# Down product of a short last tile: the high and low parts of the activations in one stationary block, two matmuls per chunk instead of three

### What is the reference?

```python
xs = xf[tok]                                            # 8192 rows, sorted by expert
hgu = lax.ragged_dot(xs, w_gate_up, group_sizes) + b_gate_up[e_sorted]
gate = jnp.minimum(hgu[:, :D_FF], SWIGLU_LIMIT)
up = jnp.clip(hgu[:, D_FF:], -SWIGLU_LIMIT, SWIGLU_LIMIT)
act = (up + 1) * (gate * jax.nn.sigmoid(gate * SWIGLU_ALPHA))
y = lax.ragged_dot(act, w_down, group_sizes) + b_down[e_sorted]
y = y * gate_sorted[:, None].astype(y.dtype)
out = jnp.zeros((t, d), y.dtype).at[tok].add(y)
```

### What does the change do?

A slot whose last tile has at most 64 tokens (widths up to 192, 320 and 448) is told by a new column of the slot table. In it VectorE copies the low part of that tile's 64 columns beside the high part, into columns 64 to 127 of the same block; one stationary block then meets the high and the low weights, and the high rows and the low rows of the result come out in partitions 0 to 63 and 64 to 127. ScalarE scales both, and GpSimd adds them before the scatter, which sends 64 rows of this tile. The product low with low is computed too.

```diff
+HALF_WIDTHS = (192, 256, 320, 384, 448, SLOT)
...
+            def half_tile(s, dh, fp, j):
+
+                if fp == 0:
+                    pe.wait_ge(y_free, 2 * ST * s + (ST - j) * dh + OPEN)
+                    pe.wait_ge(tail_ready, 2 * s + 1)
+                if fp == DUNITS - 1:
+                    pe.wait_ge(tail_ready, 2 * s + 2)
+                for f in range(FU):
+                    for b in range(2):
+                        pe.matmul(psY[j][:], actT[:, 0, FU * fp + f, j * P:(j + 1) * P], wD[fp][:, b, f, :],
+                                  start=(fp == 0 and f == b == 0), stop=(fp == DUNITS - 1 and f == FU - 1 and b == 1))
+
             def down(s, dh, fp, kind):
...
                 with pe.If(kind > 2):
-                    down_tile(s, dh, fp, 3)
-                with pe.If(kind > 1):
-                    down_tile(s, dh, fp, 2)
-                down_tile(s, dh, fp, 1)
+                    with pe.If(kind == 5):
+                        half_tile(s, dh, fp, 3)
+                    with pe.If(kind > 5):
+                        down_tile(s, dh, fp, 3)
+                    with pe.If(kind == 3):
+                        half_tile(s, dh, fp, 2)
+                    with pe.If(kind > 3):
+                        down_tile(s, dh, fp, 2)
+                with pe.If(kind == 1):
+                    half_tile(s, dh, fp, 1)
+                with pe.If(kind > 1):
+                    down_tile(s, dh, fp, 1)
                 down_tile(s, dh, fp, 0).then_inc(down_done, 1)
...
+            def tail_low(s, width, kind, f0, f1):
+
+                def place(tail):
+                    if tail:
+                        c0 = tile_count(width) * P - P
+                        dve.wait_ge(act_lo, OPEN + NF * s + f1)
+                        v.tensor_copy(actT[:, 0, f0:f1, c0 + DH:c0 + P], actT[:, 1, f0:f1, c0:c0 + DH].bitcast(F32)
+                                      ).then_inc(tail_ready, 1)
+                    else:
+                        dve.sem_inc(tail_ready, 1)
+
+                with_tail(dve, kind, width, place)
...
+                tail_low(s, width, kind, 0, NF - 2)
                 for f in range(NF - 2, NF):
                     act_low(s, f, width)
+                tail_low(s, width, kind, NF - 2, NF)
...
+                    if tail:
+                        nc.scalar.mul(y[0:DH, last, :], psY[last][0:DH, :], share[0:DH, last:tiles])
+                        nc.scalar.mul(sig[dh][0:DH, :], psY[last][DH:P, :], share[DH:P, last:tiles]).then_inc(y_free, ST - last)
...
+                    if tail:
+                        g.tensor_tensor(y[0:DH, tiles - 1, :], y[0:DH, tiles - 1, :], sig[half][0:DH, :], ALU.add
+                                        ).then_inc(tail_added, 1)
+                        pool.wait_ge(tail_added, OPEN + 2 * s + half + 1)
...
+                        rows = slice(0, DH if tail and j == tiles - 1 else P)
```

More of the change, by code:

```diff
@@ L1137 @@
 TILE_WIDTHS = (256, 384, SLOT)
-EXPERT, PE_CLASS, TILE_CLASS, USED = range(4)
-ENTRY = 4
+HALF_WIDTHS = (192, 256, 320, 384, 448, SLOT)
+EXPERT, PE_CLASS, TILE_CLASS, HALF_CLASS, USED = range(5)
+ENTRY = 5
 def routing_stage(nc, io, scratch, keep):
@@ L1322, in _ @@
             v.tensor_copy(entry[:, USED:USED + 1], slot_end[:, E - 1:E])
-            for column, widths in ((PE_CLASS, PE_WIDTHS), (TILE_CLASS, TILE_WIDTHS)):
+            for column, widths in ((PE_CLASS, PE_WIDTHS), (TILE_CLASS, TILE_WIDTHS), (HALF_CLASS, HALF_WIDTHS)):
                 kind = entry[:, column:column + 1]
@@ L1383, in by_class @@
             by_class(eng, kind, widths[half:], body, first + half)
[L1386 to L1398, removed]
 def for_first_slot(eng, keep, body):
@@ L1428, in experts_stage @@
     OPEN, OPEN_DMA = 1, 16
+    SHARES = 16 * (ST + 1)
     ORDER = (("g", 2), ("g", 3), ("g", 4), ("g", 5), ("g", 6), ("g", 7), ("d", 0), ("d", 1),
@@ L1465, in experts_stage @@
         y_out = sem("y_out")
+        tail_ready, tail_added = sem("tail_ready"), sem("tail_added")
         dest_ready, pick_ready, share_in = sem("dest_ready"), sem("pick_ready"), sem("share_in")
@@ L1476, in use_of, with with_tail @@
             return KD + USES * s + n
+        def with_tail(eng, kind, width, body):
+            last = 2 * tile_count(width) - 3
+            with eng.If(kind == last):
+                body(True)
+            with eng.If(kind > last):
+                body(False)
         def per_bank(width):
@@ L1551, in gather @@
                         ).then_inc(x_in, 16 if j < tiles - 1 else 16 * (ST - tiles + 1))
[L1553 to L1573, removed]
+            def scatter(s, half, width, kind):
+                tiles = tile_count(width)
+                def send(tail):
+                    pool.wait_ge(y_free, OPEN + ST * (2 * s + half) + ST)
+                    if half == 0:
+                        pool.wait_ge(dest_ready, 2 * s + 2)
+                    if tail:
[3 more added lines that the diff above has]
+                    else:
+                        pool.sem_inc(tail_added, 1)
+                    pool.sem_inc(scatter_go, 1)
+                    for j in range(tiles):
+                        rows = slice(0, DH if tail and j == tiles - 1 else P)
+                        g.indirect_dma_start(
+                            out=scratch["h"].rearrange("r (h c) -> (r h) c", h=2),
+                            out_offset=bass.IndirectOffsetOnAxis(ap=dest[rows, j, half:half + 1], axis=0),
+                            in_=y[rows, j, :], in_offset=None, compute_op=ALU.add).then_inc(y_out, 16 if j < tiles - 1 else 16 * (ST - tiles + 1))
+                with_tail(pool, kind, width, send)
@@ new lines, in shares, with fetch @@
+            def shares(s, width, kind):
+                tiles = tile_count(width)
+                def fetch(tail):
+                    pool.wait_ge(pick_ready, s + 1)
+                    pool.sem_inc(share_go, 1)
+                    for j in range(tiles):
+                        rows = slice(0, DH if tail and j == tiles - 1 else P)
+                        g.indirect_dma_start(
+                            out=share[rows, j:j + 1], out_offset=None, in_=scratch["gates"],
+                            in_offset=bass.IndirectOffsetOnAxis(ap=pick[rows, j:j + 1], axis=0)
+                            ).then_inc(share_in, 16 if tail or j < tiles - 1 else SHARES - 16 * (tiles - 1))
+                    if tail:
+                        g.indirect_dma_start(
+                            out=share[DH:P, tiles - 1:tiles], out_offset=None, in_=scratch["gates"],
+                            in_offset=bass.IndirectOffsetOnAxis(ap=pick[0:DH, tiles - 1:tiles], axis=0)
+                            ).then_inc(share_in, SHARES - 16 * tiles)
+                with_tail(pool, kind, width, fetch)
@@ L1588, in first_half, with rest @@
                     activate(s, width, pair)
-            def rest(s, width):
+            def rest(s, width, kind):
                 activate(s, width, 2)
-                shares(s, tile_count(width))
+                shares(s, width, kind)
                 activate(s, width, 3)
                 for half in range(2):
-                    scatter(s, half, tile_count(width))
-            for opened in (swish_ready, act_ready):
+                    scatter(s, half, width, kind)
+            for opened in (swish_ready, act_ready, tail_added):
                 pool.sem_inc(opened, OPEN)
@@ L1600, in _ @@
             pool.dma_start(bgu[:], io["b_gate_up"]).then_inc(y_out, OPEN_DMA)
-            over_slots(pool, keep, (0, TILE_CLASS, TILE_WIDTHS, first_half),
-                       (1, TILE_CLASS, TILE_WIDTHS, lambda s, width: gather(s + 1, width)),
-                       (0, TILE_CLASS, TILE_WIDTHS, rest))
+            used = table_entry(pool, keep, 0, USED, NSLOTS)
+            with pool.Fori(0, NSLOTS) as s:
+                with pool.If(s < used):
+                    now, after = (table_entry(pool, keep, s + d, TILE_CLASS, len(TILE_WIDTHS)) for d in range(2))
+                    kind = table_entry(pool, keep, s, HALF_CLASS, len(HALF_WIDTHS))
+                    by_class(pool, now, TILE_WIDTHS, lambda width: first_half(s, width))
+                    by_class(pool, after, TILE_WIDTHS, lambda width: gather(s + 1, width))
+                    by_class(pool, now, TILE_WIDTHS, lambda width: rest(s, width, kind))
         @block.tensor
@@ L1668, in _ @@
                     by_class(pe, kind, PE_WIDTHS, lambda width: gate_up(s, width))
-                    tiles = table_entry(pe, keep, s, TILE_CLASS, len(TILE_WIDTHS))
+                    tiles = table_entry(pe, keep, s, HALF_CLASS, len(HALF_WIDTHS))
                     after = table_entry(pe, keep, s + 1, TILE_CLASS, len(TILE_WIDTHS))
@@ L1730, in sigmoid @@
                 act.wait_ge(swish_ready, OPEN + NF * s + (f - 1 if f > 1 else 0))
+                if f == 1:
+                    act.wait_ge(tail_added, OPEN + 2 * s)
```

(28 more changed lines are left out.)

### What does the profiler show before the change?

The page is one execution under the profiler, slowest core; times in us unless marked ns, Lnnn a source line. Parts: engine busy times, 40 slices in busy tenths (PEclk is TensorE's granted clock), DMA queues, the critical chain, the costliest instruction groups (busy, mean ns, idle before and its releaser), DMA issues. The chain is left out here.

```text
span 4224.3 us, 72896 instructions
## 1 busy us (share of the span) xinstructions
PE 3836.3 (91%) x21852; PEld 3343.9 (79%) x21853; DVE 2709.7 (64%) x5168; ACT 1870.7 (44%) x3501; POOL 1686.8 (40%) x1163
## 2 busy tenths in 40 slices
PE   7996989985994799999999999999999999999975
PEld 6785867774783798988988899888898989898861
DVE  7776546666996465766665566777667555557644
ACT  3222335553330345555463544565555434446533
POOL 0000133674552334534443444454454344445433
PEclk9998999997996899999999999999999999999985
DMA  3112112224440556666573656776667535657654
GB/s 121 50 40 88 45 34 59 62 76 145 156 155 30 169 166 188 210 194 188 170 230 113 187 166 176 222 212 192 192 179 233 153 115 161 171 152 222 188 132 149
DMA packets 474723, 621.93 MB, mean 147 GB/s; under 512 B 70017, under 2 KB 337026, under 8 KB 474338
## 3 DMA queue, kind: packets, MB, share of 16 engines
q1 hardware_dynamic: 420546, 495.09, 36.5%
q0 software_dynamic: 37664, 85.26, 9.9%
q10 hardware_dynamic: 16128, 38.15, 2.3%
HBM read 529.40 MB, written 89.03 MB: 146 GB/s over the span
## 5 line engine op out<-in xcount | busy, mean ns | idle before, releaser
L1636 PE MATMUL ex_ps_ring<-ex_xT,ex_wg 128*128 128x320 f32 (+5 forms) x4096 | 1202.3, 294 | 0.0
L1646 PE MATMUL ex_ps_y<-ex_wd,ex_actT 128*128 128x512 f32 x3888 | 951.7, 401 | 54.9 <-ACT ex_y L1745 36.5
L1634 PE MATMUL ex_ps_ring<-ex_xT,ex_wg 128*128 128x320 f32 (+2 forms) x3840 | 923.5, 326 | 11.0 <-issue 11.0
L1646 PEld LDWEIGHTS ex_ps_y<-ex_wd,ex_actT 128*128 128x128 f32 x3888 | 725.3, 190 | 231.3 <-ACT ex_y L1745 44.5
L1636 PEld LDWEIGHTS ex_ps_ring<-ex_xT,ex_wg 128*128 128x128 f32 x4096 | 774.8, 189 | 12.3
L1796 DVE TENSOR_TENSOR ex_wg<-ex_raw,ex_wg 128x1024 fp32r<-128x1024 f32 x516 | 653.5, 1267 | 163.8 <-ACT ex_wg L1688 96.2
L1634 PEld LDWEIGHTS ex_ps_ring<-ex_xT,ex_wg 128*128 128x128 f32 x3840 | 666.0, 188 | 35.3 <-issue 11.4
L1631 PE MATMUL ex_ps_ring<-ex_xT,ex_wg 128*128 128x384 f32 (+2 forms) x2176 | 683.1, 374 | 3.1 <-DVE ex_wg L1796 1.4
L1560 POOL DMA_INDIRECT hidden<-ex_y,ex_dest x162 | 269.0, 1660 | 887.8 <-ACT ex_y L1745 844.5
L1688 ACT CAST ex_wg<-ex_raw 128x1024 fp32r<-128x1024 f32 x384 | 401.1, 1045 | 351.7 <-PE ex_ps_ring L1636 351.6
L1583 POOL TENSOR_TENSOR ex_up<-ex_gate,ex_up 128x256 f32<-128x256 f32 (+2 forms) x256 | 414.5, 1621 | 283.4 <-DVE ex_up L1839 283.4
(11 more groups left out here) (269 smaller groups left out, 5238.0 us busy)
## 6 DMA issues: line engine op xcount, KB each, us to landing
ex_raw<-in_w_gate_up SPq DMA_DIRECT2D x258, 1024.0 KB, 5.4
ex_raw<-in_w_down SPq DMA_DIRECT2D x128, 1024.0 KB, 5.1
branches<-at_o ACTq DMA_DIRECT2D x48, 264.0 KB, 2.1
mi_rows<-branches SPq DMA_DIRECT2D x16, 792.0 KB, 6.1
at_v<-values SPq DMA_DIRECT2D x48, 256.0 KB, 3.1
ga_x<-in_x SPq DMA_DIRECT2D x16, 512.0 KB, 3.3
ro_x<-in_x SPq DMA_DIRECT2D x16, 512.0 KB, 3.3
mi_x<-in_x SPq DMA_DIRECT2D x16, 512.0 KB, 3.6
```

Source lines behind the costliest of these rows:

```text
L1634: pe.matmul(ring[i][:, 0:width], hi, xT[:, b, k, 0:width], start=(first and b == 0), stop=False)
L1636: ins = pe.matmul(ring[i][:, 0:width], lo, xT[:, 0, k, 0:width], start=False, stop=last)
L1646: ins = pe.matmul(psY[j][:], actT[:, a, FU * fp + f, j * P:(j + 1) * P], wD[fp][:, b, f, :], start=(fp == 0 and m == 0), stop=(fp == DUNIT ...
```

### How fast was the old version?

| | before |
|---|---|
| median of three runs | 4230.96 us |
| the profiled execution, its span | 4226.03 us, 4224.3 us |
| TensorE busy over the span | 3836.3 us (91%) |
| VectorE, ScalarE, GpSimd busy | 2709.7, 1870.7, 1686.8 us |
| mean granted TensorE clock | 0.954 |
| down product (L1646), all 3888 matmuls | 951.7 us, from 1471.8 to 4092.0 us |
| ScalarE's waits ahead of `copy_out` (L1745), 1470 to 4095 us | 316.3 us for TensorE (39 times), 116.9 us for the scatter's DMA (12 times) |
| GpSimd, product of two 128x512 float32 tiles (L1583) | 2142 ns |

### Faster or slower?

The edit cost 1.7% of the run time.

The changed kernel takes 4301.61 us (median of 4; 4296.5 to 4307.59) against 4232.05 us before: a ratio of 1.017, 95% interval 1.0157 to 1.0183. The profiled execution took 4307.59 us and its span is 4305.8 us. It is 70 us slower, where 4240 us had been forecast with a range that ended at 4272.

A forecast was written before the change was run, and what follows sets the result against it. TensorE was taken to bound the experts' stage. About 70 us less work, mostly given back, left 10 us gained; longer tail (16) and copies with branches (4) cost 20: 4231 - 10 + 20 = 4241, predicted 4240 us, range 4198 to 4272.

The forecast's parts named there:

- the copy stands behind the last bank and the last split of the weights: Start of the down product: the short tile comes first, and TensorE waits for VectorE's copy, some 0.45 us long.
- a wait of 2.8 us: Wide slot, start of down: TensorE ready at 2040.44, split ends at 2042.81, copy some 0.45 us, so it stands 2.8 us.
- this wait costs its own length and no more: Wide slot's down product: 2.8 us of standing plus 0.7 us for releasing the accumulator lose 3.5 of 3.9 us.
- a slot that was to gain 0.4 us: Slot of width 320: 3.5 of 3.9 us lost, so ten wide slots gain about 4 us.
- the late start of a slot of 192: Down starts near 2122 instead of 2116.20; this eats the 3.66 us wait between halves and leaves 3.1 us lost.
- 2 us for the scatter: Narrow slot: the first half's scatter comes about 3 us later, shorter scatters return part; 2 us net, 16 us in all.
- 16 matmuls fewer are worth 3.9 us in a slot of 192: Down product of a narrow slot: 3.9 us gained against 3.1 us lost; eight slots gain 6 us.
- The second scaling at 0.7 us: Down product: releasing the short tile's accumulator takes two scalings instead of one, 0.7 us more.
- The longer way to the scatter: After down: second scaling, GpSimd addition of about 2.1 us and later start delay ScalarE's next banks; 16 us for narrow slots.
- Two slots whose last tile ends at 448: Experts' stage: beside ten slots of 320 and eight of 192, two more may be 448 wide; no time was given.
- Two more copies and the branches at about 4 us: Two more copies on VectorE and more branches cost about 4 us.

### Why was the prediction wrong?

The main cause of the outcome is the wait of TensorE for the low part placed beside the high part. It holds the down product of 20 slots for 105.7 us in all, and behind it matmuls run at half clock. Without the copies and the wait the kernel took 4229.49 us, with them 4301.61 us. With the copies made two features at a time among the gate and up banks, where TensorE hardly waits for them (2.1 us in all), it took 4254.03 us. So about 48 of the 72 us go with the late place of the copies and TensorE's wait for them, and the other 24 stay with the early copies.

The wait does not add its whole length. The kernel with the copies and the wait was idle for 56 us more than the one without them, as the new wait took the place of some 50 us of others, and its TensorE was busy for 27 us more with the same matmuls, which I read as half clock behind the wait. Together these are the 83 us that copies and wait add in the table below. A wait alone put into the old kernel, in 18 slots at the end of the gate and up banks, took it from 4232.3 to 4362.28 us. That wait cost more, as TensorE resumed only 3.3 us after its release, so this run shows that TensorE is not free to wait there and not the size.

The stage's time from the first bank to the last down matmul, by the profiled executions, one for each, of kernels that add one part at a time:

| kernel | stage | step |
|---|---|---|
| before | 2691.0 us | |
| two matmuls per chunk alone | 2660.0 us | -31.0 |
| and the second scaling, the addition, the 64-row scatter and their branches | 2678.1 us | +18.1 |
| and the second fetch of the gates | 2685.4 us | +7.3 |
| and the copies with the wait for them (the change) | 2768.1 us | +82.7 |

Point by point:

- That the copy stands behind the last bank and the last split of the weights, and that TensorE reaches the short tile first and waits: right. In slots of 320 a wait of 2.8 us was forecast. 3.40 us was measured where TensorE had stood 0.61 us before, so the start came 2.8 us later as forecast. That is in part luck: the 2.8 us were read in a slot of width 384, which has no short tile and where TensorE had not stood at all, and the copy takes 1.15 us and not 0.45.
- That this wait costs its own length and no more: wrong, and this is the main step that failed. The sum had no term for the clock. After waits of 3.40 us the next four matmuls took from 1.19 to 2.08 us, after those of 7.7 to 8.6 us always 2.07 or 2.08 us. In slots of 320 the first half took 18.89 us with the wait and 17.15 us without copies and wait, 1.7 us in each, so a slot that was to gain 0.4 us lost 1.5. Over the stage TensorE was busy for 27 us more. The Trainium skill, "TensorE: Matmul & The Clock Gate", Part 1, describes a gate that passes half of the pulses when the engine has been idle and all of them after sustained activity; the levels of 0.50 and 1.00 here agree with it.
- That the late start of a slot of 192 would eat the 3.66 us which TensorE waited between the halves: mis-sized. That gap was 2.47 us in the mean, 3.66 us being one of the longest, and it fell to 1.16 us. So 1.3 us were absorbed of a start delayed by 6.9 us, where 5.8 us had been forecast. All terms of the prediction for such a slot, the matmul saving and 2 us for the scatter included, add up to a loss of 1.2 us; it lost 4.9 us.
- That 16 matmuls fewer are worth 3.9 us in a slot of 192 once the waits are counted: wrong. With the two matmuls alone, and no copy, scaling or addition, these slots fell by 0.3 us, and TensorE's saving turned up as waits. VectorE was busy for 14.73 of 15.00 us ahead of the wait in one such slot of the changed kernel, GpSimd for 12.83 and ScalarE for 10.80; that VectorE sets the pace there is a reading and was not tested. In slots of 320 the matmuls were worth 3.0 us, in the two that TensorE runs 512 wide 3.7 us.
- The second scaling at 0.7 us: right in wide slots, where the gap between the halves went from 0.50 to 1.23 us. The longer way to the scatter was charged 16 us, with an addition of about 2.1 us that took 1.31; leaving out the second scaling and the addition gave 18 us back, both effects together.
- Two slots whose last tile ends at 448 were counted as a possibility and put at nothing. They are there, 20 slots and not 18, and cost 8 us together.
- Two more copies and the branches at about 4 us: too little. The twelve slots without a short tile took 15 us more in the change, and 9 us more already with the matmul count alone. The cause of this is open.

In the profiled executions the stage grew by 77 us, where the forecast's terms make 10: the ten slots of 320 took 15 us more (forecast 4 less), the eight of 192 39 us more (forecast 10), the two others with a short tile 8 us (0) and the rest 15 us (4).

### What carries over to other kernels?

Fewer matmuls pay only where TensorE sets the pace, so read the saving per kind of slot: here 37 of 75 us arrived. A new wait at the seam between two stages costs its length at the consumer, less the waits whose place it takes, plus what the engine then loses at half clock: here 106 - 50 + 27 us. A preparation that joins the end of another engine's queue is such a wait. Before adding a small operation to an engine's queue, look at what that engine and its neighbour do at that moment, not only at its busy share over the span.

### What did the runs show of the hardware?

VectorE's copy of float32 from SBUF to SBUF waits for a GpSimd product of two SBUF operands that started before it. All 20 first copies of the change started beside such a product and ended 0.21 to 0.22 us after its end; they took from 0.87 to 1.42 us. The timeline of the changed kernel shows one: the product ends at 1570.97, the copy at 1571.19.

```profile
1569.13 1.84 POOL L1602 TENSOR_TENSOR ex_up<-ex_gate,ex_up 128x384 f32<-128x384 f32 x1 [1.49 <-DVE ex_up L1909]
...
1570.04 1.15 DVE L1881 CAST ex_actT<-ex_actT 128x384 fp32r<-128x384 f32 x1
```

In the kernel that makes the copies two features at a time among the gate and up banks, 15 of the 80 copies of 128 elements a partition met two products on GpSimd and took 1.96 to 2.42 us, where 0.23 us was the median. One of them:

```profile
1799.43 2.36 DVE L1879 CAST ex_actT<-ex_actT 128x128 fp32r<-128x128 f32 x1
```

The Trainium skill, "SBUF — State Buffer", section "SBUF: two separate sides", says that VectorE, where it uses its second ports, shares them with GpSimd as an exclusive lock, which the first to start holds for its whole instruction while the other is blocked; the durations above agree with it.

Where TensorE's wait stood ahead of its loads of the slot's classes and the branches on them, in the old kernel with the added wait, the first matmul came 3.3 us after the release in the slot that was looked at. Where the wait stood directly ahead of the matmul it came 0.05 us after the copy's end. That the loads and branches make the difference is read from their place and was not tested apart.
